# Last token tiles of at most 64 tokens with two down matmuls per chunk, and a second place for a slot's result

## The diff under test

The table gets a fifth column, the class of a slot in steps of 64 tokens. Where the slot's last 128-token tile holds at most 64 tokens (classes 1, 3 and 5 of that column), its low part is copied by DVE into columns 64 to 127 of the high part, in two steps of four chunks each. PE then does two matmuls per chunk on that tile: high x high and high x low come out in rows 0 to 63 of `psY`, low x high and low x low in rows 64 to 127. ACT takes each half of the rows with an operation of its own, the second into `sig`; POOL adds the two and scatters 64 rows. The shares of these tokens are fetched twice, once for each half of the partitions. Half 1 of a slot's result goes to the first 512 columns of `xg`, the gather buffer, instead of `y`; the copy of half 1 waits for no DMA any more, and the gather for the next slot waits for the scatters of the slot before the current one. DVE's writes of `pick` and `dest` move from unit 4 to unit 8.

```diff
+HALF_WIDTHS = (192, 256, 320, 384, 448, SLOT)
-            for column, widths in ((PE_CLASS, PE_WIDTHS), (TILE_CLASS, TILE_WIDTHS)):
+            for column, widths in ((PE_CLASS, PE_WIDTHS), (TILE_CLASS, TILE_WIDTHS), (HALF_CLASS, HALF_WIDTHS)):
...
+        results = (y, xg[:, :, 0:HALF])
...
+        def with_tail(eng, kind, width, body):
+            last = 2 * tile_count(width) - 3
+            with eng.If(kind == last):
+                body(True)
+            with eng.If(kind > last):
+                body(False)
...
@@ gather
                 pool.wait_ge(idx_ready, s + 1)
+                if not isinstance(s, int):
+                    pool.wait_ge(y_out, OPEN_DMA + 32 * ST * (s - 1))
                 pool.sem_inc(gather_go, 1)
@@ scatter
+                    if tail:
+                        g.tensor_tensor(results[half][0:DH, tiles - 1, :], results[half][0:DH, tiles - 1, :], sig[half][0:DH, :], ALU.add
+                                        ).then_inc(tail_added, 1)
+                        pool.wait_ge(tail_added, OPEN_TAIL + 2 * s + half + 1)
+                    else:
+                        pool.sem_inc(tail_added, 1)
+                    pool.sem_inc(scatter_go, 1)
+                    for j in range(tiles):
+                        rows = slice(0, DH if tail and j == tiles - 1 else P)
...
+                            in_=results[half][rows, j, :], in_offset=None, compute_op=ALU.add).then_inc(y_out, 16 if j < tiles - 1 else 16 * (ST - tiles + 1))
@@ shares
+                    if tail:
+                        g.indirect_dma_start(
+                            out=share[DH:P, tiles - 1:tiles], out_offset=None, in_=scratch["gates"],
+                            in_offset=bass.IndirectOffsetOnAxis(ap=pick[0:DH, tiles - 1:tiles], axis=0)
+                            ).then_inc(share_in, SHARES - 16 * tiles)
@@ tensor
+            def half_tile(s, dh, fp, j):
+                if fp == 0:
+                    pe.wait_ge(y_free, 2 * ST * s + (ST - j) * dh + OPEN)
+                    pe.wait_ge(tail_ready, 2 * s + 1)
+                if fp == DUNITS // 2:
+                    pe.wait_ge(tail_ready, 2 * s + 2)
+                for f in range(FU):
+                    for b in range(2):
+                        pe.matmul(psY[j][:], actT[:, 0, FU * fp + f, j * P:(j + 1) * P], wD[fp][:, b, f, :],
+                                  start=(fp == 0 and f == b == 0), stop=(fp == DUNITS - 1 and f == FU - 1 and b == 1))
+
             def down(s, dh, fp, kind):
...
                 with pe.If(kind > 2):
-                    down_tile(s, dh, fp, 3)
+                    with pe.If(kind == 5):
+                        half_tile(s, dh, fp, 3)
+                    with pe.If(kind > 5):
+                        down_tile(s, dh, fp, 3)
+                    with pe.If(kind == 3):
+                        half_tile(s, dh, fp, 2)
+                    with pe.If(kind > 3):
+                        down_tile(s, dh, fp, 2)
+                with pe.If(kind == 1):
+                    half_tile(s, dh, fp, 1)
                 with pe.If(kind > 1):
-                    down_tile(s, dh, fp, 2)
-                down_tile(s, dh, fp, 1)
+                    down_tile(s, dh, fp, 1)
                 down_tile(s, dh, fp, 0).then_inc(down_done, 1)
@@ sigmoid
+                if f < 2:
+                    act.wait_ge(tail_added, OPEN_TAIL + 2 * s + f - 1)
@@ copy_out
-                act.wait_ge(y_out, OPEN_DMA + 16 * ST * (2 * s + dh))
...
+                def keep_y(tail):
+                    act.wait_ge(down_done, 2 * DUNITS * s + DUNITS * (dh + 1))
+                    if dh == 0:
+                        act.wait_ge(y_out, OPEN_DMA + 32 * ST * s)
+                        act.wait_ge(share_in, SHARES * s + SHARES)
+                    last = tiles - 1
+                    if tail:
+                        nc.scalar.mul(results[dh][0:DH, last, :], psY[last][0:DH, :], share[0:DH, last:tiles])
+                        nc.scalar.mul(sig[dh][0:DH, :], psY[last][DH:P, :], share[DH:P, last:tiles]).then_inc(y_free, ST - last)
+                    else:
+                        nc.scalar.mul(results[dh][:, last, :], psY[last][:], share[:, last:tiles]).then_inc(y_free, ST - last)
+                    for j in reversed(range(last)):
+                        nc.scalar.mul(results[dh][:, j, :], psY[j][:], share[:, j:j + 1]).then_inc(y_free, 1)
@@ vector
+            def tail_low(s, width, kind, f0, f1):
+                def place(tail):
+                    if tail:
+                        c0 = tile_count(width) * P - P
+                        dve.wait_ge(act_lo, OPEN + NF * s + f1)
+                        v.tensor_copy(actT[:, 0, f0:f1, c0 + DH:c0 + P], actT[:, 1, f0:f1, c0:c0 + DH].bitcast(F32)
+                                      ).then_inc(tail_ready, 1)
+                    else:
+                        dve.sem_inc(tail_ready, 1)
+                with_tail(dve, kind, width, place)
...
-                    if n == 4:
+                    if n == 8:
                         dve.wait_ge(y_out, OPEN_DMA + 32 * ST * s)
...
+                    if n == GATED - PAIR:
+                        tail_low(s, width, kind, 0, NF // 2)
...
+                tail_low(s, width, kind, NF // 2, NF)
```

More of the change, by code:

```diff
@@ L1139 @@
 TILE_WIDTHS = (256, 384, SLOT)
-EXPERT, PE_CLASS, TILE_CLASS, USED = range(4)
-ENTRY = 4
+HALF_WIDTHS = (192, 256, 320, 384, 448, SLOT)
+EXPERT, PE_CLASS, TILE_CLASS, HALF_CLASS, USED = range(5)
+ENTRY = 5
 def routing_stage(nc, io, scratch, keep):
@@ L1385, in by_class @@
             by_class(eng, kind, widths[half:], body, first + half)
[L1388 to L1400, removed]
 def for_first_slot(eng, keep, body):
@@ L1429, in experts_stage @@
     PAIR = 4
-    OPEN, OPEN_DMA = 1, 16
+    OPEN, OPEN_DMA, OPEN_TAIL = 1, 16, 2
+    SHARES = 16 * (ST + 1)
     ORDER = (("g", 2), ("g", 3), ("g", 4), ("g", 5), ("g", 6), ("g", 7), ("d", 0), ("d", 1),
@@ L1467, in experts_stage @@
         y_out = sem("y_out")
+        tail_ready, tail_added = sem("tail_ready"), sem("tail_added")
         dest_ready, pick_ready, share_in = sem("dest_ready"), sem("pick_ready"), sem("share_in")
@@ L1553, in gather @@
                         ).then_inc(x_in, 16 if j < tiles - 1 else 16 * (ST - tiles + 1))
[L1555 to L1575, removed]
+            def scatter(s, half, width, kind):
+                tiles = tile_count(width)
+                def send(tail):
+                    pool.wait_ge(y_free, OPEN + ST * (2 * s + half) + ST)
+                    if half == 0:
+                        pool.wait_ge(dest_ready, 2 * s + 2)
+                    if tail:
[8 more added lines that the diff above has]
+                        g.indirect_dma_start(
+                            out=scratch["h"].rearrange("r (h c) -> (r h) c", h=2),
+                            out_offset=bass.IndirectOffsetOnAxis(ap=dest[rows, j, half:half + 1], axis=0),
+                            in_=results[half][rows, j, :], in_offset=None, compute_op=ALU.add).then_inc(y_out, 16 if j < tiles - 1 else 16 * (ST - tiles + 1))
+                with_tail(pool, kind, width, send)
@@ new lines, in shares, with fetch @@
+            def shares(s, width, kind):
+                tiles = tile_count(width)
+                def fetch(tail):
+                    pool.wait_ge(pick_ready, s + 1)
+                    pool.sem_inc(share_go, 1)
+                    for j in range(tiles):
+                        rows = slice(0, DH if tail and j == tiles - 1 else P)
+                        g.indirect_dma_start(
+                            out=share[rows, j:j + 1], out_offset=None, in_=scratch["gates"],
+                            in_offset=bass.IndirectOffsetOnAxis(ap=pick[rows, j:j + 1], axis=0)
+                            ).then_inc(share_in, 16 if tail or j < tiles - 1 else SHARES - 16 * (tiles - 1))
+                    if tail:
+                        g.indirect_dma_start(
+                            out=share[DH:P, tiles - 1:tiles], out_offset=None, in_=scratch["gates"],
+                            in_offset=bass.IndirectOffsetOnAxis(ap=pick[0:DH, tiles - 1:tiles], axis=0)
+                            ).then_inc(share_in, SHARES - 16 * tiles)
+                with_tail(pool, kind, width, fetch)
@@ L1590, in first_half, with rest @@
                     activate(s, width, pair)
-            def rest(s, width):
+            def rest(s, width, kind):
                 activate(s, width, 2)
-                shares(s, tile_count(width))
+                shares(s, width, kind)
                 activate(s, width, 3)
                 for half in range(2):
-                    scatter(s, half, tile_count(width))
+                    scatter(s, half, width, kind)
+            pool.sem_inc(tail_added, OPEN_TAIL)
             for opened in (swish_ready, act_ready):
@@ L1602, in _ @@
             pool.dma_start(bgu[:], io["b_gate_up"]).then_inc(y_out, OPEN_DMA)
```

(34 more changed lines are left out.)

## The computation

```python
xs = xf[tok]                                              # rows sorted by expert
hgu = lax.ragged_dot(xs, w_gate_up, group_sizes) + b_gate_up[e_sorted]
gate = jnp.minimum(hgu[:, :D_FF], SWIGLU_LIMIT)
up = jnp.clip(hgu[:, D_FF:], -SWIGLU_LIMIT, SWIGLU_LIMIT)
act = (up + 1) * (gate * jax.nn.sigmoid(gate * SWIGLU_ALPHA))
y = lax.ragged_dot(act, w_down, group_sizes) + b_down[e_sorted]
y = y * gate_sorted[:, None].astype(y.dtype)
out = jnp.zeros((t, d), y.dtype).at[tok].add(y)           # D_MODEL = D_FF = 1024
```

## Where the time went without the edit

| engine | busy us | share of the span | instructions |
|---|---|---|---|
| PE (matmul) | 3811.4 | 90% | 21660 |
| PEld (weight load) | 3344.2 | 79% | 21661 |
| DVE | 2725.7 | 64% | 5822 |
| ACT | 1881.6 | 44% | 3489 |
| POOL | 1686.2 | 40% | 1163 |

### Profiler output for the unedited kernel

One profiled execution on the slowest core, in us unless ns is written; L12 is line 12 of the kernel. 1 busy time (PEld: TensorE's weight loads), 2 busy tenths in 40 slices (PEclk: granted clock), 3 DMA queues, 4 the chain that ended last, 5 costly groups with the idle time before them and its releaser, 6 DMA issues. The chain is left out here.

```text
span 4229.9 us, 73184 instructions
## 1 busy us (share of the span) xinstructions
PE 3811.4 (90%) x21660; PEld 3344.2 (79%) x21661; DVE 2725.7 (64%) x5822; ACT 1881.6 (44%) x3489; POOL 1686.2 (40%) x1163
## 2 busy tenths in 40 slices
PE   7997988874995799999999999999999999999975
PEld 6875877774784798988988899888898989898861
DVE  7776646666996565766675566777667555557644
ACT  3222335553330345555453445565555434446543
POOL 0000133664452334544443444454444344445433
PEclk9998999997996899999999999999999999999985
DMA  3112112224440456666573656766667535657654
GB/s 121 50 40 88 45 34 59 64 74 138 162 151 32 162 166 189 208 194 189 167 234 109 191 163 179 221 209 195 193 179 231 155 114 162 172 152 223 187 131 149
DMA packets 474726, 621.96 MB, mean 147 GB/s; under 512 B 70017, under 2 KB 337026, under 8 KB 474338
## 3 DMA queue, kind: packets, MB, share of 16 engines
q1 hardware_dynamic: 420546, 495.09, 36.2%
q0 software_dynamic: 37664, 85.26, 9.7%
q10 hardware_dynamic: 16128, 38.15, 2.3%
HBM read 529.40 MB, written 89.03 MB: 146 GB/s over the span
## 5 line engine op out<-in xcount | busy, mean ns | idle before, releaser
L1638 PE MATMUL ex_ps_ring<-ex_xT,ex_wg 128*128 128x320 f32 (+5 forms) x4096 | 1203.1, 294 | 0.0
L1648 PE MATMUL ex_ps_y<-ex_wd,ex_actT 128*128 128x512 f32 x3888 | 951.5, 401 | 53.6 <-ACT ex_y L1747 36.6
L1636 PE MATMUL ex_ps_ring<-ex_xT,ex_wg 128*128 128x320 f32 (+2 forms) x3840 | 923.4, 326 | 9.8 <-issue 9.8
L1648 PEld LDWEIGHTS ex_ps_y<-ex_wd,ex_actT 128*128 128x128 f32 x3888 | 725.9, 190 | 229.1 <-ACT ex_y L1747 44.6
L1638 PEld LDWEIGHTS ex_ps_ring<-ex_xT,ex_wg 128*128 128x128 f32 x4096 | 775.4, 189 | 12.2
L1798 DVE TENSOR_TENSOR ex_wg<-ex_raw,ex_wg 128x1024 fp32r<-128x1024 f32 x516 | 653.9, 1267 | 165.1 <-ACT ex_wg L1690 97.6
L1636 PEld LDWEIGHTS ex_ps_ring<-ex_xT,ex_wg 128*128 128x128 f32 x3840 | 665.9, 188 | 34.1 <-issue 10.2
L1633 PE MATMUL ex_ps_ring<-ex_xT,ex_wg 128*128 128x384 f32 (+2 forms) x2176 | 683.2, 374 | 3.0 <-DVE ex_wg L1798 1.2
L1562 POOL DMA_INDIRECT hidden<-ex_y,ex_dest x162 | 268.4, 1657 | 887.5 <-ACT ex_y L1747 844.3
L1690 ACT CAST ex_wg<-ex_raw 128x1024 fp32r<-128x1024 f32 x384 | 401.1, 1044 | 344.7 <-PE ex_ps_ring L1638 344.5
L1585 POOL TENSOR_TENSOR ex_up<-ex_gate,ex_up 128x256 f32<-128x256 f32 (+2 forms) x256 | 414.3, 1621 | 282.4 <-DVE ex_up L1841 282.4
(11 more groups left out here) (265 smaller groups left out, 5226.2 us busy)
## 6 DMA issues: line engine op xcount, KB each, us to landing
ex_raw<-in_w_gate_up SPq DMA_DIRECT2D x258, 1024.0 KB, 5.7
ex_raw<-in_w_down SPq DMA_DIRECT2D x128, 1024.0 KB, 4.9
branches<-at_o ACTq DMA_DIRECT2D x48, 264.0 KB, 2.1
mi_rows<-branches SPq DMA_DIRECT2D x16, 792.0 KB, 6.2
at_v<-values SPq DMA_DIRECT2D x48, 256.0 KB, 3.0
ga_x<-in_x SPq DMA_DIRECT2D x16, 512.0 KB, 3.3
ro_x<-in_x SPq DMA_DIRECT2D x16, 512.0 KB, 3.3
mi_x<-in_x SPq DMA_DIRECT2D x16, 512.0 KB, 3.3
```

What stands on the lines that cost most here:

```text
L1636: pe.matmul(ring[i][:, 0:width], hi, xT[:, b, k, 0:width], start=(first and b == 0), stop=False)
L1638: ins = pe.matmul(ring[i][:, 0:width], lo, xT[:, 0, k, 0:width], start=False, stop=last)
L1648: ins = pe.matmul(psY[j][:], actT[:, a, FU * fp + f, j * P:(j + 1) * P], wD[fp][:, b, f, :], start=(fp == 0 and m == 0), stop=(fp == DUNIT ...
```

## Forecast, written ahead of the run

The prediction took PE to set the pace in the experts' stage. Matmuls saved 74 us, less 13 for copies, 4 for branches and 3 for placing and fetch: 54 us off, 4172 us, range 4152 to 4200.

## Timing with the edit

Slower: a run takes 2.9% more time than it did.

The changed kernel took 4347.62 us (median of 4 runs, 4342.32 to 4349.50), the kernel before in the same session 4227.17 us (4 runs): a ratio of 1.0286, 95% interval 1.0274 to 1.0298. It is 120 us slower where 54 us less were forecast, and outside the range of 4152 to 4200 us.

What follows compares the result with a forecast made beforehand.

Steps and rivals of the forecast that it cites:

- 74 us of matmuls off: Experts' down phase: 19 slots each drop 16 matmuls at PE's pace of 0.245 us, 74 us less.
- 20 us of new costs on: Costs added on the path in the experts' stage: 13 us second copies, 4 us PE branches, 3 us placing and fetch.
- PE sets the pace in the experts' stage, so matmuls that go come off the end: Experts' down matmuls: PE busy 951.5 us, idle 53.6 before them; dropped ones save 74 us if feeders keep up.
- 19 slots have a short tile: Experts' slots ending in at most 64 tokens: 8 of 192, 10 of 320 and one of two of 512.
- The second copy costs 0.69 us per slot, 13 us: Down phase: PE waits for ACT's two copies of the short tile; the extra 0.69 us in 19 slots returns 13 us.
- Branches on PE, 4 us: Experts' stage: one to four more PE branches per step add 4 us to issue waits that were 11.6 us.
- DVE's second placing and POOL's extra fetch, 3 us: Placing due before down step 2, one more share fetch before the last activations: 3 us for the 18 shorter slots.
- ACT's 120 us of waits for the scatter are off the path: ACT's 120.2 us of scatter waits go, but PE hardly waited for weights ACT then splits late: counted as nothing.
- The strongest way to the other side: feeders can't follow, 4241 us: Down phase: ACT, DVE and weights lag, 74 us become waits, copies and branches add 15 us; slower had chance 0.06.

## Review

### Why the prediction was wrong

The forecast was 54 us less: 74 us of matmuls off, 20 us of new costs on. The main cause of the outcome is not in that sum at all. The change adds code to ScalarE's (ACT's) loop over slots, and this put the last two instructions of that loop, the one that counts and the one that jumps back, where ACT's sequencer stands still three times in each empty turn while instructions are fetched. The loop has 47 turns and the data fill 32. Each of the 15 empty turns at the end of the experts' stage then takes 8.3 us instead of 0.62, and every engine waits at the barrier behind it: 128.4 us instead of 18.9. Eight spare instructions ahead of that loop took the changed kernel from 4347.6 to 4239.5 us. 54 never-executed instructions in the kernel before, which put those two instructions in the same place and change no computation, took it from 4227.3 to 4357.4 us; with 59 it took 4240.3. That is shown.
Point by point (the narrow slots are the 17 of 192, 224 and 256 tokens):

- *PE sets the pace in the experts' stage, so matmuls that go come off the end.* Right for the 12 slots of 320 and 512 tokens: their down phases went from 458.9 to 422.6 us, 3.0 us each, against 3.9 from the pace of the matmuls alone. Wrong for the 8 slots of 192 tokens, with the same 16 matmuls fewer each: at best (ACT's loop moved, DVE's code reordered) they took 554.6 us in all, where they had taken 543.8. In the kernel before, their down phases already took 29.0 us each, and those of the slots of 256 tokens, with as many matmuls, 25.1: PE was idle for 26.0 of their 232.2 us, and was not alone in pacing them. An average over the stage had hidden this. Eight times 3.9 us, 31 of the 74 forecast, did not come off. Even in the best run PE's idle time in these down phases rose by 22.1 us, and the granted clock was at its lower level for 37.5 us of them instead of 13.7. At half speed 23.8 us more cost up to 11.9 us, an estimate; together with the idle time that is 34 us, as much as the matmuls would have saved. What PE waited for is known in part (the next three points); that the added idle time brought the lower clock is not shown.
- *19 slots have a short tile.* There were 20; both slots of 512 did.
- *The second copy costs 0.69 us per slot, 13 us.* The copies took 0.68 us. PE's waits for them went from 36.6 to 39.5 us in the changed kernel (32.3 + 7.2), and to 49.8 (40.1 + 9.7) with ACT's loop moved and DVE's code reordered, 13.2 us more than before. The size was right there, and mostly hidden behind other waits in the changed kernel itself.
- *Branches on PE, 4 us.* Too small: PE's issue waits in the down phase went from 11.6 to 22.4 us. The gate and up phase of the 12 slots of 320 and 512 grew by about 6 us and that of the three of 384 by about 2, in every version of the changed kernel; no run isolated this.
- *DVE's second placing and POOL's extra fetch, 3 us.* PE waited 17.1 us for that placing, in the eight slots of 192 tokens.
- *ACT's 120 us of waits for the scatter are off the path.* They vanished and no gain shows: with ACT's loop moved by 190 instructions the stage was 1.4 us shorter than before.
- *The strongest way to the other side: feeders can't follow, 4241 us.* This is what happened in the narrow slots, beside a cause that it did not name. VectorE (DVE) stood still for 2.3 to 4.5 us at one jump in all 17 narrow slots, 57.9 us in sum, which the kernel before did not do; with its code reordered, and ACT's loop moved by 190 instructions in both runs, the time fell from 4229.5 to 4216.9 us.

So two steps failed. The larger one is a term put at nothing: the sum priced what an engine executes and not the code that the change adds to its loop, which was worth 110 us at the barrier. The other is the 74 us for matmuls that go, of which the 192-token slots gave nothing. That the net is 120 us on the slow side is 110 us of empty turns on ACT and 10 us of a stage whose narrow slots lost 37 us and whose wide ones won 28.

### What to carry to other kernels

Count the instructions that a change adds to each engine's loop, above all in loops with a fixed number of turns of which some are empty, and look at the gap before the next barrier and at the packets of the instruction queue before any explanation by data. Where code grew and a stage got slower, a few spare instructions ahead of the loop are a cheap test: if they move the time by more than they take, the place of the code is what is measured, and a change should be judged with that taken out. And before a matmul is priced at its pace, compare slots that have equally many of them: 29.0 against 25.1 us said that in the 192-token ones PE was not alone in setting the pace. Look at the granted clock of the same stretches, too, before all of a loss is put down to waits.

### What the runs showed of the hardware

- Five never-executed instructions more or fewer in ACT's loop made 117 us of difference (4240.3 with 59, 4357.4 with 54), the longer loop being the faster.
- Where no standstill showed, an empty turn took 0.62 us on ACT, 0.76 on DVE and 0.74 on PE; with three standstills, 8.3 us on ACT, in which the instruction queue moved 5.0 packets of 8192 bytes.
- Real turns pay in every version. At the jump back of each of 32 real turns ACT's sequencer stood for 2.4 to 2.8 us in the kernel before, 3.0 to 5.0 in the changed one and 2.4 to 4.9 with its loop moved by 190, each time with a packet of the instruction queue in the gap. The other gaps of over 1 us behind a branch on ACT, in the experts' stage, depend on the place: 0.0 us with the changed kernel's loop moved by 190 (4229.5 us), 36.6 with 8 (4239.5); in the kernel before, 5.5 (4226.1), and 57.7 with ACT's and DVE's loops moved (4236.6). This count leaves out a gap in which the engine starts work that it already had.
- DVE's standstill did not follow the place of its loop: it stood still for 2.3 to 4.5 us in each narrow slot at the jump over the 115 instructions of the widest width, and moving its whole loop by 137 changed nothing (58.6 and 58.7 us). Seven of the 17 gaps in the changed kernel took 2.3 us and hold one packet of the instruction queue, the other ten took 4.0 to 4.5 us and hold two. Where a standstill falls counts for more than its length: with the narrow width's code last it fell in the 15 wide slots (51.1 us), whose time did not change, and the kernel was 12.6 us faster. Why that jump stalls, and the jump over 106 instructions in the same place of the kernel before did not, stays open.
- The wait that a profile puts down to another engine can be a fetch: DVE's 4.94 us "for ACT" went on for 2.7 us after ACT was done, and two packets of the instruction queue started in its sequencer's gap.
